# Another order of small steps in sliding attention and at the beginning of a four-layer kernel

**Profile.** How to read it: one execution, slowest core, us unless ns; L and a number is a source line. 1 busy time by engine, 2 the same in 40 slices (tenths; PEclk the granted TensorE clock), 3 DMA queues, 4 the chain that set the end, 5 groups by cost and what they waited for, 6 DMA issues and landing times.

```text
span 2350.3 us, 29177 instructions
## 1 busy us (share of the span) xinstructions
PE 2330.2 (99%) x11489; PEld 1930.2 (82%) x11493; DVE 706.0 (30%) x1173; ACT 936.4 (40%) x1868; POOL 1082.1 (46%) x888
## 2 busy tenths in 40 slices
PE   9999999999999999999999999999999999999998
PEld 7888888888868888888887888888898778888887
DVE  3424320223474310323446321101142564100113
ACT  4525432333664432433446233223233662332331
POOL 5633644443524544444444454444454504544443
PEclk9999999999999999999999999999999999999999
DMA  5321333332303333332321343333333202433332
GB/s 187 87 63 54 117 99 95 99 97 69 99 19 104 106 100 99 95 99 81 99 86 32 99 126 99 95 99 94 99 100 80 77 1 90 126 102 95 99 96 75
DMA packets 156943, 213.73 MB, mean 91 GB/s; under 512 B 33615, under 2 KB 81479, under 8 KB 156807
## 3 DMA queue, kind: packets, MB, share of 16 engines
q1 hardware_dynamic: 153424, 203.24, 29.2%
q10 hardware_dynamic: 3383, 8.62, 1.1%
HBM read 209.18 MB, written 2.10 MB: 90 GB/s over the span
## 4 chain that ended last, share of the span: by engine, by line
PE 94%; DVE 3%; ACT 2%; issue 1%; POOL 0%; DMA 0%; DVEq 0%; SPq 0%; ACTq 0%; POOLq 0%
PE PS L343 45%; PE PS L345 40%; PE PS L1614 1%; PE PS L463 1%; PE PS L1592 1%; PE PS L2515 1%; PE PS L2502 0%; PE PS L2107 0%; DVE SM L1672 0%; ACT JUNK L509 0%; ACT WH L307 0%; DVE X L594 0%; PE PS L1151 0%; PE PS L444 0%; PE PS L2506 0%
## 5 line engine op out<-in xcount | busy, mean ns | idle before, releaser
L318 POOL TENSOR_TENSOR WL<-WS,WH 128x512 fp32r<-128x512 f32 (+2 forms) x764 | 979.8, 1292 | 1060.8 <-ACT WH L307 1037.4
L307 ACT ACTIVATE WH<-WS 128x512 fp32r<-128x512 f32 (+2 forms) x766 | 473.3, 625 | 1166.2 <-PE PS L343 586.2
L343 PE MATMUL PS<-AH,WH 128*128 128x512 f32 (+1 forms) x1776 | 597.5, 368 | 2.3 <-ACT AH L480 1.7
L343 PE MATMUL PS<-AL,WH 128*128 128x512 f32 (+1 forms) x1776 | 593.4, 366 | 0.2 <-DVE AL L491 0.2
L343 PE MATMUL PS<-AH,WL 128*128 128x512 f32 x1584 | 586.8, 389 | 0.0
L343 PEld LDWEIGHTS PS<-AH,WH 128*128 128x128 f32 x1776 | 309.5, 188 | 58.3 <-issue 2.8
L343 PEld LDWEIGHTS PS<-AL,WH 128*128 128x128 f32 x1776 | 309.8, 189 | 55.5 <-issue 0.7
L343 PEld LDWEIGHTS PS<-AH,WL 128*128 128x128 f32 x1584 | 296.8, 188 | 61.6
L345 PE MATMUL PS<-WH,h_HL 128*128 128x512 f32 x864 | 336.1, 389 | 0.0
L345 PE MATMUL PS<-WH,h_HH 128*128 128x512 f32 x864 | 336.1, 389 | 0.0
L345 PE MATMUL PS<-WL,h_HH 128*128 128x512 f32 x864 | 336.1, 389 | 0.0
(11 more groups left out here) (362 smaller groups left out, 1893.1 us busy)
## 6 DMA issues: line engine op xcount, KB each, us to landing
WS<-in_mlp_w_up_dram SPq DMA_DIRECT2D x128, 256.0 KB, 2.8
WS<-in_mlp_w_down_dram SPq DMA_DIRECT2D x128, 256.0 KB, 2.8
WS<-in_ffn_w_gate_dram SPq DMA_DIRECT2D x176, 128.0 KB, 2.1
WS<-in_ffn_w_up_dram SPq DMA_DIRECT2D x176, 128.0 KB, 2.2
WS<-in_ffn_w_down_dram SPq DMA_DIRECT2D x88, 256.0 KB, 2.6
WS<-in_gla_w_in_dram SPq DMA_DIRECT2D x48, 256.0 KB, 2.7
WS<-in_even_w_in_dram SPq DMA_DIRECT2D x48, 256.0 KB, 2.6
WS<-in_odd_w_in_dram SPq DMA_DIRECT2D x32, 256.0 KB, 2.6
```

The lines of the kernel that those rows point to most:

```text
L307: e.activation(WH[:, s, 0:n], WS[:, s, 0:n], ACT.Copy).then_inc(hi.sem, hi.tick(i))
L318: e.tensor_tensor(WL[:, s, 0:n], WS[:, s, 0:n], WH[:, s, 0:n].bitcast(F32), ALU.subtract).then_inc(lo.sem, lo.tick(i))
L343: return e.matmul(PS[b][0:mw, cs], weight[:, s, m * mw:(m + 1) * mw], x[:, cs], start=start, stop=stop, skip_group_check=head is not None)
```

**Starting point.**

| what | value |
|---|---|
| median time | 2352.13 us (3 runs, 2352.09 to 2352.26) |
| the profiled execution's own time | 2352.17 us |
| its span in the trace | 2350.3 us |
| TensorE (PE) busy | 2330.2 us, 99% |
| ScalarE (ACT) busy | 936.4 us, 40% |
| VectorE (DVE) busy | 706.0 us, 30% |
| GpSimd (POOL) busy | 1082.1 us, 46% |
| TensorE busy from 0 to 36 us, the beginning | 32.03 us |
| TensorE busy from 640 to 706 us, most of sliding attention | 62.00 us |

**Task.**

```python
def rms_norm(x, w):
    y = x * lax.rsqrt(jnp.mean(x * x, axis=-1, keepdims=True) + 1e-6)
    return y * w

def first_block(x, ...):
    for i in range(2):
        h = rms_norm(x, ln_mix_pre[i])
        m = gla_mixer(h, ...) if i == 0 else swa_sink_mixer(h, ...)
        x = x + rms_norm(m, ln_mix_post[i])
        f = sq_relu_mlp(rms_norm(x, ln_mlp_pre[i]), mlp_w_up[i], mlp_w_down[i])
        x = x + rms_norm(f, ln_mlp_post[i])
    return x

def swa_sink_mixer(h, w_in, b_in, sinks, w_out, b_out):
    # 16 query heads of 64, 2 key/value heads, blocks of 128 tokens, window 128
    q, k, v = split(h @ w_in + b_in)
    kb, vb = banded(k), banded(v)              # the block before and the block itself
    s = einsum('bnqkgd,bnskd->bnkgqs', q, kb) * 64 ** -0.5
    s = where(valid, s, -inf)
    mx = maximum(max(s), sink)
    e = exp(s - mx)
    p = e / (sum(e) + exp(sink - mx))
    return einsum('bnkgqs,bnskd->bnqkgd', p, vb) @ w_out + b_out
```

**Patch.** At the beginning: the transpose of the scale columns comes ahead of the first tile's transposes; tile 0 is scaled by ScalarE and no more by VectorE; the squares of tile 2 are summed by VectorE and no more by ScalarE; and ScalarE's first weight parts are placed between features in another order. In sliding attention: VectorE divides before it copies the transposed probabilities; ScalarE evicts the last query bank ahead of the exponentials of step 3; and VectorE's half of a query eviction waits for each half of ScalarE's and no more for both.

```diff
@@ pe_gla @@
             def first_half():
+                w.wait_ge(ld["ident"], 0)
+                w.wait_ge(ld["vecs"], 0)
+                e.transpose(PS[BB[0]][:, 0:NV], TB[0:NV, 0, 0:P], CK[0:NV, C_ID:C_ID + NV]).then_inc(
+                    mm.sem, mm.tick("vecs"))
+                held[BB[0]] = (ve, "vecs")
                 for t in range(2):
-                    w.wait_ge(ld["ident"], 0)
-                    w.wait_ge(ve, "hn", "n0", t)
+                    w.wait_ge(ve if t else sc, "hn", "n0", t)
...
-                    if t == 0:
-                        w.wait_ge(ld["vecs"], 0)
-                        e.transpose(PS[BB[0]][:, 0:NV], TB[0:NV, 0, 0:P], CK[0:NV, C_ID:C_ID + NV]).then_inc(
-                            mm.sem, mm.tick("vecs"))
-                        held[BB[0]] = (ve, "vecs")
@@ act_gla @@
-            for i in range(4):
+            w.wait_ge(po, "rstd", "n0", 0)
+            e.activation(Y[:, 0, :], X[:, 0, :], ACT.Copy, scale=stc(7, 0)).then_inc(sc.sem, sc.tick("hn", "n0", 0))
+            for i in range(2):
                 weight_hi(e, w, i)
             act_feat(e, w, "n0", 0, BA, V_MIXPRE, [], range(2))
-            for t in range(2, 4):
-                w.wait_ge(ld[f"x{t}"], 0)
-                act_sumsq(e, w, "n0", t)
-                weight_hi(e, w, t + 2)
-            act_feat(e, w, "n0", 0, BA, V_MIXPRE, [], range(2, 4))
+            for i in range(2, 4):
+                weight_hi(e, w, i)
+            w.wait_ge(ld["x3"], 0)
+            act_sumsq(e, w, "n0", 3)
+            for i in range(4, 6):
+                weight_hi(e, w, i)
+                act_feat(e, w, "n0", 0, BA, V_MIXPRE, [], [i - 2])
             act_feat(e, w, "n0", 1, BA, V_MIXPRE, [])
@@ dve_gla @@
-            for t in range(2):
-                dve_norm_out(e, w, "n0", t)
             w.wait_ge(mm, "vecs")
             e.tensor_copy(VC[:, :], PS[BB[0]][:, 0:NV]).then_inc(ve.sem, ve.tick("vecs"))
+            dve_norm_out(e, w, "n0", 1)
+            w.wait_ge(ld["x2"], 0)
+            e.scalar_tensor_tensor(Y[:, 2, :], X[:, 2, :], 1.0, X[:, 2, :], ALU.mult, ALU.mult,
+                                   accum_out=stc(5, 2)).then_inc(ve.sem, ve.tick("sq2"))
+            w.wait_ge(ve, "sq2")
+            e.tensor_scalar(stc(6, 2), stc(5, 2), 1.0 / D, 1e-6, ALU.mult, ALU.add).then_inc(
+                ve.sem, ve.tick("ms", "n0", 2))
             dve_feat(e, w, "n0", 0, BA, V_MIXPRE, [], range(2))
-            for t in range(2, 4):
-                dve_norm_mid(e, w, "n0", t)
-                dve_norm_out(e, w, "n0", t)
+            dve_norm_out(e, w, "n0", 2)
+            dve_norm_mid(e, w, "n0", 3)
+            dve_norm_out(e, w, "n0", 3)
@@ dve_attention @@
-                v = u - 2
-                if 0 <= v < n and rest and A.copier(v, 1) is ve:
-                    o = A.turned(v, 1)
-                    w.wait_ge(mm, "turned", name, v, 1)
-                    if v >= 2:
-                        w.wait_ge(mm, "pv", name, v - 2)
-                    e.tensor_copy(o, PS[A.tb + 1][:, 0:o.shape[1]]).then_inc(ve.sem, ve.tick("turned", name, v, 1))
+                def copied(v):
+                    if 0 <= v < n and rest and A.copier(v, 1) is ve:
...
+                if not A.spread:
+                    copied(u - 2)
                 x = u - 1
...
                     for par in range(2):
                         if A.divider(par) is ve:
                             divide(e, A, x, par, ve)
+                if A.spread:
+                    copied(u - 2)
@@ act_swa @@
-                                     bias=VC[r, V_BQ + c:V_BQ + c + 1]).then_inc(sc.sem, sc.tick("swa.q", c))
+                                     bias=VC[r, V_BQ + c:V_BQ + c + 1]).then_inc(sc.sem, sc.tick("swa.q", c, z))
...
             act_attention(e, w, SWA, [2], exps=False)
-            act_attention(e, w, SWA, [3], rest=False)
             q_out(1, [3])
             act_attention(e, w, SWA, [3], exps=False)
+            act_attention(e, w, SWA, [3], rest=False)
@@ dve_swa @@
                 for c in [4 * g + m for m in ms]:
-                    w.wait_ge(sc, "swa.q", c)
                     for z in range(2):
+                        w.wait_ge(sc, "swa.q", c, z)
```

More of the change, by code:

```diff
@@ L1685, in dve_attention @@
                                         ALU.add).then_inc(ve.sem, ve.tick("sink", name, u))
-                v = u - 2
-                if 0 <= v < n and rest and A.copier(v, 1) is ve:
-                    o = A.turned(v, 1)
-                    w.wait_ge(mm, "turned", name, v, 1)
-                    if v >= 2:
-                        w.wait_ge(mm, "pv", name, v - 2)
-                    e.tensor_copy(o, PS[A.tb + 1][:, 0:o.shape[1]]).then_inc(ve.sem, ve.tick("turned", name, v, 1))
+                def copied(v):
+                    if 0 <= v < n and rest and A.copier(v, 1) is ve:
+                        o = A.turned(v, 1)
+                        w.wait_ge(mm, "turned", name, v, 1)
+                        if v >= 2:
+                            w.wait_ge(mm, "pv", name, v - 2)
+                        e.tensor_copy(o, PS[A.tb + 1][:, 0:o.shape[1]]).then_inc(ve.sem, ve.tick("turned", name, v, 1))
+                if not A.spread:
+                    copied(u - 2)
                 x = u - 1
```

**Estimate beforehand.** TensorE, busy 99% of the span, was taken to bound the kernel, leaving only its idle time to win. Gains of 0.3 + 1.1 + 0.4 + 0.5 = 2.3 us, less 0.3 us, gave 2350.1 us, range 2348.5 to 2352.1 us.

**After the run.** About level: a run takes 0.25% less time than it did.

The changed kernel took 2347.52 us (median of 12 runs, 2345.92 to 2347.68), the one before 2352.19 us beside it. The ratio is 0.9975, with a 95% interval of 0.9967 to 0.9983: faster by 0.25%. The forecast was 2350.1 us within 2348.5 to 2352.1 us, so the gain of 4.67 us is over twice the forecast 2.0 us and outside the range.

What follows compares the result with a forecast made beforehand.

Steps and rivals of the forecast that it cites:

- the gain of the order: Sliding attention: division ahead of the copy shortens 1.5 us of waits for probabilities, same work then precedes value product; 0.5 us.
- the 1.0 us "behind ScalarE's exponentials": Sliding attention: TensorE's idle time of 1.0 us behind ScalarE's exponentials stays, so no gain was counted.
- the ceiling of 4.0 us for attention: Sliding attention: TensorE's idle time the change can reach, 1.5 + 1.1 + 1.0 + 0.4 = 4.0 us.
- The 1.1 us for the last query eviction: Sliding attention: with that eviction ahead of step 3's exponentials, VectorE's copy comes over 1 us sooner; 1.1 us won.
- The 0.4 us for the halves: Sliding attention: TensorE's wait behind the halves of the query evictions, counted as won; 0.4 us.
- wait of 1.6 us before the first transposes: Beginning: ScalarE, busy with tile 1's squares and slower than VectorE, now scales tile 0, so the 1.6 us stay.
- The 0.3 us taken off for waits that move on: Sliding attention: waits move on to following steps, where VectorE has little room; 0.3 us off the summed gain.
- The way to the other side: Sliding attention: later exponentials and copies make TensorE wait about 1.5 us more in steps 4 to 6; ends at 2353.3 us.
- the 0.3 us of the beginning: Beginning: of 0.8 us TensorE waits before the second run of matmuls, 0.2 to 0.4 us won, say 0.3.

**Why the prediction was wrong.**

**Main cause of the outcome.** VectorE divides ahead of the copy of transposed probabilities. With this order alone put back in the changed kernel, the stretch of sliding attention (from a run of twelve matmuls of the second query projection to the run of 84 of the output projection, 80.12 us before and 74.84 us after) grew by 3.53 us; with the order alone changed in the kernel before, it shrank by 3.58 us, and the kernel took 2348.6 us against 2352.1 us in runs with an undisturbed clock. The order acts in five of attention's steps, every second one, which took 4.11 to 4.18 us with the copy first and take 3.44 to 3.58 us with the division first.

**The step that failed: the gain of the order was sized at 0.5 us.** The prediction took a wait of 1.5 us in total for VectorE's division, said that the copy would only move in front of the product with the values, and so gave a third of it. It measured 3.53 us. Of the 4.1 us between the forecast gain of 2.0 us and the 6.1 us that the traces show, this term makes up 3.0 us. Three things were wrong.

1. The copy doesn't cost as much in its new place. It depends on TensorE's last transposes of a step, the division only on ScalarE's sums, and TensorE wants the division's result first and the copy's behind the transposes that use it, 0.53 us later (659.42 and 659.95 us in the changed kernel). In the kernel before VectorE idled 0.50 to 0.58 us for those transposes in three of the five steps and held back a division that had all it needed; with the division first nothing waited for the copy.
2. A wait was put down to the wrong engine. The prediction left the 1.0 us "behind ScalarE's exponentials" as not touched. Nothing in the program makes those transposes wait for exponentials as such; they wait for the division, and for ScalarE's copy of what stood in their bank before, which had ended at 684.78 us in the step shown here. In the kernel before:

```profile
685.43 0.69 DVE L1718 TENSOR_TENSOR s_S<-s_S,SM 128x512 f32<-128x512 f32 x1
...
685.88 0.26 ACT L1655 ACTIVATION_READ_ACCUMULATOR s_S<-PS,SM 128x1 f32 x1
...
686.26 0.63 PE L1592 MATMUL PS<-CK,s_S 128*128 128x128 f32 x4 [0.54 <-ACT s_S L1655]
```

   The division ends at 686.12 us and the read of a sum at 686.14 us; the view names the later one. With ScalarE's last query eviction alone moved, the waits for the division (1.5 us) and those put down to ScalarE (1.0 us) stayed; with the order alone changed, both went.

3. The waits themselves read too short, so that the ceiling of 4.0 us for attention was too low; it gained 5.28 us. With the order put back in the changed kernel, one such wait is listed as 0.48 us. But there the transposes start 1.09 us after the mask matmuls ahead of them (659.14 and 660.23 us), and in the changed kernel 0.45 us after (658.97 and 659.42 us), where nothing is waited for: 0.64 us. In the changed kernel the record of the mask matmuls ends 0.16 us after the transposes have started (659.58 and 659.42 us); where the transposes wait, this end covers 0.16 us of the gap. The whole stretch shows the same (length, then busy us and instructions of PE, PEld, DVE, ACT and POOL, clock, DMA; before, then after):

```profile
626.06:706.18 80.12, 76.12 (x517) 58.06 (x516) 54.74 (x121) 54.57 (x186) 25.21 (x23) 1.00 0.11 35
625.28:700.12 74.84, 74.84 (x518) 58.32 (x516) 53.16 (x121) 54.18 (x186) 25.19 (x23) 1.00 0.12 38
```

   Before, 4.00 us of the stretch are idle and after none, and the records of the same matmuls cover 1.28 us less: 5.28 us. The Trainium skill ("Perfetto Trace Analysis", section "Tensor Engine Instruction (MATMUL, LD_WEIGHTS)") says that the reported end of a matmul is an estimate from its size and no observed end; this trace agrees, with 0.48 us listed of 0.64 us.

**What held.** TensorE bounds the kernel, none of its work was removed, and the gain is its idle time. The 1.1 us for the last query eviction: moving it alone brought 1.27 us. Putting it back in the changed kernel cost only 0.56 us, since there VectorE starts its half of the eviction 0.71 us after ScalarE and not 1.43 us, which leaves a wait of 0.4 us. The 0.4 us for the halves: putting them back cost 0.47 us. Added one after the other, the eviction brought 1.27 us (80.12 to 78.85 us), the halves 0.48 us (to 78.37 us) and the order 3.53 us (to 74.84 us): 5.28 us together. (The last two kernels also have the new beginning, which doesn't touch the stretch: without it all of attention's change gives 74.79 us.) Of the wait of 1.6 us before the first transposes nothing was forecast to be won, and they start at 8.03 us where they started at 8.08 us (only 0.3 us of the wait is still listed, since the warm-up matmuls ahead took 6.28 us and not 5.20 us). The 0.3 us taken off for waits that move on were not there. The way to the other side, later exponentials and copies that hold TensorE up by about 1.5 us and end at 2353.3 us (which counts the 0.3 us of the beginning as won), did not come: no wait is left in the stretch.

**The beginning was sized at 0.3 us and brought 0.78 us.** Of these, 0.42 us are those of the prediction: the second run of matmuls starts at 14.54 us where it started at 15.43 us, then waits 0.28 us for VectorE's features, and the low-rank matmuls that follow start at 35.56 us where they started at 35.98 us. Nearly all of the rest, 0.33 us, arises at 40 us, in code that is the same in both kernels. Before:

```profile
40.12 0.63 ACT L307 ACTIVATE WH<-WS 128x512 fp32r<-128x512 f32 x1 [2.38 <-PE PS L444]
```

After:

```profile
39.37 0.63 ACT L307 ACTIVATE WH<-WS 128x512 fp32r<-128x512 f32 x1 [2.05 <-PE PS L444]
```

ScalarE starts this 0.75 us sooner, 0.33 us more than the 0.42 us by which TensorE is ahead. The gate's projection waits on what ScalarE and VectorE do next. Before, the chain of waits has 0.37 us of "issue" on ScalarE there, time for which the profile shows no cause; after, it has none. All four kernels with the old beginning have it (idle of 2.38 to 2.40 us ahead of L307) and all four with the new one lack it (2.05 us). Why was not tried and stays open. How firm the 0.78 us are: the run of 168 matmuls near 592 us starts at 592.64 to 592.87 us in the four traces with the old beginning and at 591.82 to 592.03 us in the four with the new one, so the beginning is worth 0.6 to 1.1 us.

**What stays open in the main cause.** In three of the five slow steps VectorE was idle ahead of the copy, so there the ring set the pace: TensorE's last transposes of a step, the copy, the division, TensorE's first transposes of the next step. In the last two VectorE wasn't idle: it worked without a gap, and a small operation on 4 columns, of 0.16 us otherwise, took 0.54 and 1.03 us in them beside GpSimd's weight part, and ended with it (684.31 us beside 684.29 us, 692.07 us beside 692.06 us). How much of these two steps' 0.6 to 0.7 us is the ring and how much this lengthening was not separated; both steps came down and went up again with the order. The lengthening alone makes no slow step: after the change it is still there in three steps (0.30 to 0.94 us), and these take 3.43 to 3.58 us.

**What to carry to other kernels.**

Where engines pass work round in steps, list for each engine what each operation needs and who needs it next; an operation that waits for another engine's last work of the step shouldn't stand ahead of one whose result that engine wants first. Size such a change by the length of equal steps, start to start, and not by the sum of listed waits: here steps of 4.1, 3.4 and 4.1 us alternated in the trace of the kernel before, and showed some 3 us to be won before any experiment. Before a wait is left out of a sum because of the engine it names, look in the program for what the waiting instruction waits for.

**What the runs showed of the hardware that was not expected.**

TensorE's clock fell to half for a few microseconds in a kernel that keeps it busy 99% of the time. In the trace after:

```profile
1767.00:1768.00 1.00, 1.00 (x8) 0.91 (x8) 0.19 (x1) 0.42 (x1) 0.70 (x1) 1.00 0.00 0
1768.00:1769.00 1.00, 1.00 (x5) 0.80 (x4) 0.00 (x0) 0.21 (x1) 0.00 (x0) 0.83 0.37 49
1769.00:1770.00 1.00, 1.00 (x4) 0.80 (x3) 0.00 (x0) 0.00 (x0) 0.00 (x0) 0.50 0.61 211
1770.00:1771.00 1.00, 1.00 (x4) 0.81 (x3) 0.00 (x0) 0.00 (x0) 0.00 (x0) 0.50 0.01 2
1771.00:1772.00 1.00, 1.00 (x5) 0.43 (x5) 0.00 (x0) 0.14 (x1) 0.00 (x0) 0.50 0.00 0
1772.00:1773.00 1.00, 1.00 (x7) 0.85 (x6) 0.00 (x0) 1.00 (x2) 0.43 (x1) 0.97 0.00 0
```

The granted clock (the column after POOL) goes from 1.00, which is 2.4 GHz, to 0.50, which is 1.2 GHz, and a matmul that took 0.39 us takes 0.63 us. Just before, from 1765.24 to 1767.4 us, TensorE made twenty matmuls of 8 columns each, then ordinary ones. The run of twelve matmuls behind them took 4.23 us in this trace and 2.83 us in the one before, where the clock stayed at 1.00 over the same code (1770 to 1777 us): and the changed kernel, 6.14 us ahead at the milestone before (1734.60 against 1740.74 us), was 4.53 us ahead at the one behind (1775.16 against 1779.69 us): 1.6 us, the distance of the two groups of times. The other six traces bear this out. Each of the four traces whose time is in the upper group has one such drop, and the four of the lower group have none. In three of the four it falls at this place. In the fourth, of the kernel with attention's part alone, the clock stays at 1.00 here and falls near 1276 us, where TensorE had made matmuls of 64 columns:

```profile
1276.00:1277.00 1.00, 1.00 (x8) 0.97 (x8) 0.18 (x1) 0.00 (x1) 1.00 (x2) 0.85 0.00 0
1277.00:1278.00 1.00, 1.00 (x4) 0.74 (x3) 1.00 (x2) 0.72 (x2) 1.00 (x1) 0.50 0.00 0
...
1280.00:1281.00 1.00, 1.00 (x5) 0.79 (x4) 1.00 (x1) 0.21 (x2) 1.00 (x1) 0.94 0.00 0
```

So one kernel's runs fall into two groups by whether such a drop occurs, and a gain of a few microseconds is read from one group or from milestones in the trace. The Trainium skill ("TensorE: Matmul & The Clock Gate", section "What's actually happening") has the same two states, and says that activity sets them; the trace agrees on the states, and what in the activity decided between these runs, none of them shows.
